# The fourth weight unit split behind the norm's high and low parts, and the squares of a chunk added right behind the unit that follows it

### What is the reference?

```python
def rmsnorm(x, w):
    xf = x.astype(jnp.float32)
    y = xf * lax.rsqrt(jnp.mean(xf * xf, axis=-1, keepdims=True) + EPS)
    return (y * w.astype(jnp.float32)).astype(x.dtype)

def first_block(...):
    for l in range(DEPTH):                     # DEPTH = 2
        h = _rms(x, ln1[l]) * (1 + sc1) + sh1
        x = x + g1 * _mixing(h, w_in[l], ..., w_o[l], cos, sin)
        h = _rms(x, ln2[l]) * (1 + sc2) + sh2
        x = x + g2 * _swiglu(h, w_gate[l], w_up[l], w_down[l])
    return x
...
# second part: hybrid_layer, two layers, its norm over 512 tokens in layer 0
```

### What does the change do?

At the three norms of the first part that follow another stage, and at the entry of the second part, the split of the stage's fourth unit moves from ahead of the norm to behind its high parts (ScalarE) and its low parts (VectorE). GpSimd's half follows ScalarE's. While the output projection and the down projection run, ScalarE now makes the first half of a unit's high part, then the squares, then the second half. VectorE adds a chunk's squares right behind the low part of the unit that follows the chunk, where in the down projection it added them three units later.

```diff
 (second part, ScalarE)
                 last.then_inc(nhi_done, 1)
+            if l == 0:
+                for half in range(2):
+                    high_half(st["ag"] + 3, half)
 (second part, VectorE)
             for k in range(KC):
                 low(k)
+            if l == 0:
+                next_low(st["ag"] - 1, 0, 0)
             next_low(st["ag"], 0, 0)
             next_low(st["ag"], 0, 1)
 (first part, ScalarE: norm, output projection, down projection)
             if half == 0 and l == 0:
                 for u in range(2, 4):
                     split_high(u, 0, 1)
+            else:
+                first = l * PER + (IN_UNITS + WO_UNITS if half else 0)
+                split_high(first + 3, 0, 1)
             for k in range(KC):
+                done(b, 0, k)
                 if k < KC - 1:
-                    next_high(b, 0, k)
+                    high_half(b + k + 4, 0)
                 evicted(act, b + k)
                 squared(X[:, k, :], SQ[:, k, :])
-            next_high(b, 0, KC - 1)
+                if k < KC - 1:
+                    high_half(b + k + 4, 1)
             norm(l, 1)
             for j in range(DOWN_UNITS):
                 k = j // 3
+                done(b3, 0, j)
                 if j < DOWN_UNITS - 1:
-                    next_high(b3, 0, j)
+                    high_half(b3 + j + 4, 0)
                 if j % 3 == 0 and l == DEPTH - 1:
                     act.activation(SQ2[:, k, 0:T], XX[:, k, 0:T], ACT.Square).then_inc(ctx_sq, 1)
                 if j % 3 == 2:
                     act.wait_ge(bank_read[k % 4], earlier(b3) + k // 4 + 1)
                     squared(X[:, k, :], SQ2[:, k, T:2 * T] if l == DEPTH - 1 else SQ[:, k, :])
-            next_high(b3, 0, DOWN_UNITS - 1)
+                if j < DOWN_UNITS - 1:
+                    high_half(b3 + j + 4, 1)
 (first part, VectorE: norm, output projection, down projection)
+            if l or half:
+                first = l * PER + (IN_UNITS + WO_UNITS if half else 0)
+                split_low(first + 3, 0, 1)
             for k in range(KC):
-                if k >= 2:
-                    squares_added(2 * l + 1, k - 1, SQ[:, 0, :], SQ[:, k - 1, :])
                 done(b, 0, k)
 ...
-                next_low(b, 0, k)
+                if k < KC - 1:
+                    next_low(b, 0, k)
+                    if k:
+                        squares_added(2 * l + 1, k, SQ[:, 0, :], SQ[:, k, :])
             norm(l, 1)
                 if j % 3 == 2:
-                    if k >= 2:
-                        squares_added(2 * l + 2, k - 1, sums[:, 0, :], sums[:, k - 1, :])
                     done(b3, 0, j)
 ...
-                next_low(b3, 0, j)
+                if j < DOWN_UNITS - 1:
+                    next_low(b3, 0, j)
+                if j % 3 == 2 and 1 <= k < KC - 1:
+                    squares_added(2 * l + 2, k, sums[:, 0, :], sums[:, k, :])
```

### What did one profiled run look like?

How to read it: one execution, slowest core, us unless ns; L and a number is a source line. 1 busy time by engine, 2 the same in 40 slices (tenths; PEclk the granted TensorE clock), 3 DMA queues, 4 the chain that set the end, 5 groups by cost and what they waited for, 6 DMA issues and landing times.

```text
span 2300.7 us, 41121 instructions
## 1 busy us (share of the span) xinstructions
PE 2215.9 (96%) x14780; PEld 1936.3 (84%) x14780; DVE 1273.3 (55%) x2274; ACT 1114.5 (48%) x2323; POOL 727.7 (32%) x563
## 2 busy tenths in 40 slices
PE   7999999999998999999999999999989999999998
PEld 4869998868998888878888679888879899787998
DVE  3767668776456635541353764363465664437663
ACT  3565554565555435442364653232343565647553
POOL 2504554504564221122221012212223235221443
PEclk9999999999999999999999999999999999999999
DMA  8666997677666322223222112322323335222554
GB/s 302 222 235 210 321 333 295 201 262 230 218 187 192 90 76 65 65 74 93 81 67 81 37 47 92 94 71 92 98 70 115 103 115 171 81 83 65 169 166 141
DMA packets 159781, 328.47 MB, mean 143 GB/s; under 512 B 17696, under 2 KB 21024, under 8 KB 159520
## 3 DMA queue, kind: packets, MB, share of 16 engines
q1 hardware_dynamic: 159504, 325.80, 44.4%
q0 software_dynamic: 144, 0.85, 0.1%
HBM read 325.53 MB, written 1.05 MB: 142 GB/s over the span
## 4 chain that ended last, share of the span: by engine, by line
PE 77%; issue 9%; DVE 5%; POOL 4%; ACT 2%; DMA 2%; SPq 1%; POOLq 0%; DVEq 0%; ACTq 0%
PE PS L1847 15%; PE PS L1849 15%; PE PS L1848 15%; PE PS L1892 4%; PE PS L1894 4%; PE PS L1893 4%; POOL WL L1764 3%; PE PS L730 2%; PE PS L710 1%; DMA WORK<-mods 1%; PE PS L1861 1%; PE PS L1910 1%; PE PS L1909 1%; PE PS L1911 1%; PE PS L744 1%
## 5 line engine op out<-in xcount | busy, mean ns | idle before, releaser
L1764 POOL TENSOR_TENSOR WL<-RAW,WH 128x512 fp32r<-128x512 f32 x434 | 602.0, 1389 | 1463.5 <-ACT WH L2159 1313.6
L1847 PE MATMUL PS<-AR,WH 128*128 128x256 f32 (+1 forms) x2632 | 857.9, 326 | 3.4 <-DVE AR L1615 2.0
L1848 PE MATMUL PS<-AR,WH 128*128 128x256 f32 (+1 forms) x2632 | 844.1, 321 | 0.0
L1849 PE MATMUL PS<-AR,WL 128*128 128x256 f32 (+1 forms) x2632 | 844.0, 321 | 0.0
L2159 ACT ACTIVATE WH<-RAW 128x512 fp32r<-128x512 f32 x840 | 494.2, 626 | 335.0 <-PE PS L1849 165.5
L2417 DVE TENSOR_TENSOR WL<-RAW,WH 128x512 fp32r<-128x512 f32 x434 | 375.7, 866 | 445.8 <-ACT WH L2159 444.3
L1847 PEld LDWEIGHTS PS<-AR,WH 128*128 128x128 f32 x2632 | 496.9, 189 | 58.5 <-issue 12.0
L1848 PEld LDWEIGHTS PS<-AR,WH 128*128 128x128 f32 x2632 | 497.0, 189 | 41.2 <-issue 2.4
L1849 PEld LDWEIGHTS PS<-AR,WL 128*128 128x128 f32 x2632 | 496.7, 189 | 39.9
L1892 PE MATMUL PS<-WH,AR 128*128 128x256 f32 x768 | 219.2, 285 | 0.0
L1894 PE MATMUL PS<-WH,AR 128*128 128x256 f32 x768 | 216.3, 282 | 0.0
(11 more groups left out here) (309 smaller groups left out, 3065.7 us busy)
## 6 DMA issues: line engine op xcount, KB each, us to landing
RAW<-stream SPq DMA_DIRECT2D x868, 256.0 KB, 3.1
WORK<-mods SPq DMA_DIRECT2D x144, 512.0 KB, 6.0
WORK<-stream SPq DMA_DIRECT2D x68, 256.0 KB, 4.8
C<-consts SPq DMA_DIRECT2D x1, 1088.0 KB, 7.4
XX<-xT SPq DMA_DIRECT2D x1, 1024.0 KB, 10.0
XX<-ctxT SPq DMA_DIRECT2D x1, 1024.0 KB, 6.0
outT<-XX SPq DMA_DIRECT2D x1, 1024.0 KB, 4.8
C<-consts POOLq DMA_DIRECT2D x1, 832.0 KB, 7.6
```

The costliest lines, as they stand in the source:

```text
L1764: pool.tensor_tensor(WL[:, u % 4, cut, :], raw(u, 1), WH[:, u % 4, cut, :].bitcast(f32), ALU.subtract).then_inc(lo_done[1], 1)
L1847: pe.matmul(out, WH[:, u % 4, k, :], moving[:, 0, k, :], start=(k == 0), stop=False)
L1848: pe.matmul(out, WH[:, u % 4, k, :], moving[:, 1, k, :], start=False, stop=False)
L1849: last = pe.matmul(out, WL[:, u % 4, k, :], moving[:, 0, k, :], start=False, stop=(k == KC - 1))
```

### How long did it take before?

| what | value |
|---|---|
| median of three runs (lowest, highest) | 2297.61 us (2297.28, 2299.7) |
| profiled execution: time, span | 2302.44 us, 2300.7 us |
| TensorE busy | 2215.9 us, 96% |
| weight load (PEld) busy | 1936.3 us, 84% |
| VectorE busy | 1273.3 us, 55% |
| ScalarE busy | 1114.5 us, 48% |
| GpSimd busy | 727.7 us, 32% |
| ScalarE, high part of half a unit (L2159) | 626 ns mean, x840 |
| VectorE, low part of half a unit (L2417) | 866 ns mean, x434 |
| GpSimd, low part of half a unit (L1764) | 1389 ns mean, x434 |
| TensorE's granted clock, 747.0 to 752.2 us | 0.50 of full speed |

### What was predicted before the run?

TensorE, 96% busy, was taken to bound the kernel. A loss of 10.9 us at the entry of the second part less 1.2 us gained at the first part's norms gave +9.7 us: 2307.3 us, range 2303.5 to 2311.5.

### Faster or slower?

The edit cost 0.54% of the run time.

The changed kernel takes 2308.86 us (median of 5 runs, 2308.15 to 2313.83) against 2297.28 us (5 runs, the three of the table before among them): a ratio of 1.0054, with a 95% interval of 1.0042 to 1.0065, so 9.6 to 14.9 us slower. The forecast was 2307.3 us, between 2303.5 and 2311.5.

A forecast was written before the change was run, and what follows sets the result against it.

The forecast's parts named there:

- The group waits for all three units, and ag+3 is split last: Entry of the second part: TensorE waits for ag, ag+2 and ag+3 before its first matmul, beginning 10.9 us later.
- VectorE's half of ag+3 ends last: Entry of the second part: VectorE splits ag+3 behind 16 low parts ending at 757.61 us, plus 0.87; TensorE begins about 757.8.
- The clock was low at the start anyway, so a longer idle costs little more: Entry of the second part: clock already granted at 0.50 from 747.0 to 752.2 us, so longer idle costs little more.
- The three norms of the first part give 1.2 us: First part: 0.19 us at 538 us, the same at 190 us, 0.84 us at layer 0's end; together about 1.2 gained.
- The later load of a unit in layer 1 may cost TensorE a little: Layer 1: the load waiting for the fourth unit's buffer comes some us later, which may cost TensorE a little.
- If TensorE could begin with two units of the group, the loss would not be there: Entry of the second part, strongest way to end not slower: only gains of 1.2 and 0.7 us stay, about 2295.7 us.
- 1.9 us of gains: The two-unit case's gains: 1.2 us in the first part, 0.7 us from ScalarE's earlier root at the second part's entry.

### Why was the prediction right?

The main cause: at the entry of the second part TensorE begins a group of three units on the norm, ag, ag+2 and ag+3, and before its first matmul it waits for the weights of all three. The change moved the split of ag+3 behind the norm's 16 high and 16 low parts, on which TensorE would have worked; its wait behind the sums went from 6.3 to 18.5 us. Three runs isolate it. With the entry alone put back the kernel took 2298.1 us (the kernel before: 2298.69). With the entry alone changed it took 2312.26. And with the late split kept but ag+3 left out of the begun group it took 2299.25.

- **The group waits for all three units, and ag+3 is split last: right.** The forecast had TensorE begin 10.9 us later than before; counted from the end of the sums it was 12.2 us later. In waiting behind the sums the forecast comes to 17.2 us (757.8 - 740.56), and 18.5 were measured.
- **VectorE's half of ag+3 ends last: wrong, and the term that was too small.** VectorE was through at 753.65 (its half took 0.69 us, where the forecast took the mean of 0.87). GpSimd's half ended 1.1 us later, at 754.77, because it ran beside VectorE's stream of low parts and took 5.90 us; TensorE began 0.35 us behind it. With VectorE held back until GpSimd was through, GpSimd's half took 1.26 us. The forecast's sum had no term for GpSimd's half.
- **The clock was low at the start anyway, so a longer idle costs little more: right, with a small gain.** The granted clock was 0.50 at the first matmul in both kernels, but it rose after 3.1 us of matmuls in place of 5.4, and the group with its low parts took 18.44 us in place of 19.59.
- **The three norms of the first part give 1.2 us: 0.8 in the trace, not resolved in the time.** ScalarE's root follows the sums at once at all three, where it came 0.2 us later. At the end of layer 0 the wait of 0.84 us for an addition is gone, but TensorE now waits 0.65 us for the last chunk's squares, so that the way from its last matmul on weights to its first on the norm shortens by 0.65 us in all, and by 0.06 to 0.07 at the two other norms. With only these parts changed the kernel measured 0.6 us under the kernel before, with an interval of -2 to +3 us.
- **The later load of a unit in layer 1 may cost TensorE a little: not seen.** No wait of TensorE for weights shows in the first part, and its waits for modulation loads sum to 11.7 us against 12.6.
- **If TensorE could begin with two units of the group, the loss would not be there: shown** by the run that lets it, 2299.25 us. The forecast's 2295.7 for this case counted on 1.9 us of gains. In that run's trace TensorE begins 5.70 us behind the sums in place of 6.30, but the interval of its time, -1 to +4 us against the kernel before, does not hold the whole 1.9 us.

That the total came out close, +9.7 us forecast and +11.6 measured, is in part luck: the 1.3 us that were missing in the wait and the 1.15 us that the clock gave back nearly cancel. The mechanism does not hang on it.

### What carries over to other kernels?

Before work is moved behind a norm, list what the consumer waits for ahead of its first instruction: the same move cost nothing that the runs resolve at three norms, where the group was units 0 to 2, and 12 us of waiting at the fourth, where the group held the moved unit. A unit that is split late should be multiplied late; here, leaving it out of the group that begins early was enough. And measure such a wait from the event that releases the chain (here the end of the sums), not by its place in the span: the two profiled executions reached it 4 us apart.

### What did the runs show of the hardware?

GpSimd's subtraction with both inputs in SBUF made almost no way for as long as VectorE ran two-input instructions back to back: it took 1.26 us alone, and 5.90 us where it began beside a stream of 16 low parts and a split; there it ended 1.12 us after VectorE's last. VectorE lost nothing: its 16 low parts took 6.42 us with GpSimd beside them and without. At the norm at 190 us, with 8 low parts, the same two rows of the changed kernel read:

```profile
196.83 3.22 POOL L1769 TENSOR_TENSOR WL<-RAW,WH 128x512 fp32r<-128x512 f32 x1 [9.07 <-ACT WH L2164]
...
198.22 0.69 DVE L2429 TENSOR_TENSOR WL<-RAW,WH 128x512 fp32r<-128x512 f32 x1
```

There too GpSimd ends 1.14 us behind VectorE (200.05 against 198.91). The page "SBUF — State Buffer" of the Trainium skill, section "SBUF: two separate sides", says that a VectorE instruction with two SBUF inputs and a GpSimd instruction that reads SBUF contend for a port pair that is an exclusive lock: the one that starts first has it for the whole instruction, and the other fully blocks. The trace agrees that the two do not share evenly: from GpSimd's start to VectorE's last end it is 4.78 us, and at half speed GpSimd would have been through with its 1.26 us of work after 2.5. But the page speaks of one instruction, and here GpSimd was held for the whole stream of VectorE's instructions.
